# Keys' and values' loads moved from SyncE's program to ScalarE's in a hybrid trunk kernel

### What does this kernel compute?

```python
h = rmsnorm(x, norm_w[l])
proj = jnp.einsum('bsd,dc->bsc', h, w_in[l])            # 2048 x 1024, all branches and gates
...
qkv = jax.nn.silu(causal_dwconv(jnp.concatenate([c_q, c_k, c_v], axis=-1), conv_c[l])).astype(f32)
qc, kc, vc = jnp.split(qkv, (GDN_QK_WIDTH, 2 * GDN_QK_WIDTH), axis=-1)
...
def gated_delta_chunked(q, k, v, log_a, beta):
...
    m = jnp.einsum('bhntk,bhnsk->bhnts', k, kb) * decay_strict
    sol = lax.linalg.triangular_solve(eye + m, rhs, left_side=True, lower=True, unit_diagonal=True)
...
    def step(state, inp):
        e = uc - jnp.einsum('bhlk,bhkv->bhlv', wc, state)
        o = jnp.einsum('bhlk,bhkv->bhlv', qi, state) + jnp.einsum('bhts,bhsv->bhtv', aqk, e)
        state = jnp.exp(gl)[..., None, None] * state + jnp.einsum('bhlk,bhlv->bhkv', ks, e)
...
merged = gates[:, :, 0] * y_a + gates[:, :, 1] * y_b + gates[:, :, 2] * y_c
x = x + jnp.einsum('bsd,de->bse', merged, w_o[l])
```

### What does the change do?

The two steps that load keys and values leave SyncE's list and stand in ScalarE's, with the same semaphore waits and the same places in the plan; their DMAs are issued from ScalarE and so use its queue. The values of the first window of a block stand at place 8 instead of 6.

```diff
--- before.py
+++ after.py
@@ -520,14 +520,14 @@
     if 0 <= v + 1 < dm.win:
         if (v + 1) % 4 == 0:
             put(3, "dve", "sums_spread", (v + 1) // 4)
-        put(5, "sp", "keys_in", v + 1)
+        put(5, "act", "keys_in", v + 1)
         put(7, "pe", "turn_k", v + 1)
         put(7, "act", "norms", v + 1)
         put(8, "dve", "scales", v + 1)
     if ahead:
         put(7, "act", "small_turn", v)
     if 0 <= w + 1 < dm.win:
-        put(6, "sp", "values_in", w + 1)
+        put(8 if (w + 1) % 4 == 0 else 6, "act", "values_in", w + 1)
     return at
 
 
@@ -676,23 +676,6 @@
         p.wait_taken(sp, U.no["i", w])
         sp.dma_start(D["own_h"][2, w - dm.first_own], B["vh"][:]).then_inc(S["v_out"], 16)
 
-    def wait_stored(w, tiles):
-
-        for i in range(CONVED):
-            sp.wait_ge(S["kv_out"][i], 16 * len(range(i, KV * (w // 4) + tiles, CONVED)))
-
-    def keys_in(w):
-        wait_stored(w, Q)
-        if w >= 2:
-            sp.wait_ge(S["kS"], 2 * (w - 1))
-        sp.dma_start(B["kin"][:, w % 2, :, :], D["kv"][0:Q, :, cut(w)].rearrange("t p n -> p t n")).then_inc(S["k_in"][w % 2], 16)
-
-    def values_in(w):
-        wait_stored(w, KV)
-        if w >= 1:
-            sp.wait_ge(S["tv"], 2 * w)
-        sp.dma_start(B["vin"][:], D["kv"][Q:KV, :, cut(w)].rearrange("t p n -> p t n")).then_inc(S["v_in"], 16)
-
     def blocks_out(v):
         sp.wait_ge(S["blocks"], v + 1)
         if v > 0:
@@ -751,7 +734,7 @@
             sp.wait_ge(S["ya_out"][i], 32)
 
     return dict(constants=constants, clear_inverses=clear_inverses, rows_in=rows_in, weights=weights, store_split=store_split, 
-                store_forget=store_forget, store_key=store_key, store_value=store_value, keys_in=keys_in, values_in=values_in,
+                store_forget=store_forget, store_key=store_key, store_value=store_value, 
                 store_kv=store_kv, blocks_out=blocks_out, small_in=small_in, small_out=small_out, turned_in=turned_in, inverse_in=inverse_in, store_z=store_z, store_ya=store_ya,
                 end_own=end_own)
 
@@ -1089,8 +1072,9 @@
 
 def activations(p, act):
 
-    nc, dm, B, S, U, K = p.nc, p.dm, p.buf, p.sem, p.units, p.bank
+    nc, dm, B, S, U, K, D = p.nc, p.dm, p.buf, p.sem, p.units, p.bank, p.dram
     V, Q, H, KT, KV = dm.vh, dm.qh, dm.hh, dm.kt, dm.kv
+    cut = lambda w: slice(w * P, (w + 1) * P)
     fn, eps = nc.scalar.activation, B["eps"][:, 0:1]
     M, N, G = K["M"], K["N"], K["G"]
     four = lambda t, g: t[:, 4 * g:4 * g + 4, :]
@@ -1296,6 +1280,23 @@
             act.wait_ge(S["oW"], v - 1 - dm.first_own)
         fn(four(B["dec"], g), G[g][:], ACT.Exp).then_inc(S["dexp"], 1)
 
+    def wait_stored(w, tiles):
+
+        for i in range(CONVED):
+            act.wait_ge(S["kv_out"][i], 16 * len(range(i, KV * (w // 4) + tiles, CONVED)))
+
+    def keys_in(w):
+        wait_stored(w, Q)
+        if w >= 2:
+            act.wait_ge(S["kS"], 2 * (w - 1))
+        act.dma_start(B["kin"][:, w % 2, :, :], D["kv"][0:Q, :, cut(w)].rearrange("t p n -> p t n")).then_inc(S["k_in"][w % 2], 16)
+
+    def values_in(w):
+        wait_stored(w, KV)
+        if w >= 1:
+            act.wait_ge(S["tv"], 2 * w)
+        act.dma_start(B["vin"][:], D["kv"][Q:KV, :, cut(w)].rearrange("t p n -> p t n")).then_inc(S["v_in"], 16)
+
     def take_v(w):
         if w > 0:
             act.wait_ge(S["solved"], 2 * w)
@@ -1375,7 +1376,7 @@
             p.wait_taken(act, U.no["ax", g - 1])
         fn(B["ac"][:], p.result(u)[:, 0:HALO + dm.own], ACT.Copy).then_inc(free(u), 1)
 
-    return dict(w_high=w_high, take_ba=take_ba, softmax_exp=softmax_exp, softmax=softmax, decay_rates=decay_rates, square_h=square_h, rstd=rstd, split_h=split_h, take_kv=take_kv, first_tap=first_tap, sigmoid_kv=sigmoid_kv, sigmoid=sigmoid,
+    return dict(w_high=w_high, keys_in=keys_in, values_in=values_in, take_ba=take_ba, softmax_exp=softmax_exp, softmax=softmax, decay_rates=decay_rates, square_h=square_h, rstd=rstd, split_h=split_h, take_kv=take_kv, first_tap=first_tap, sigmoid_kv=sigmoid_kv, sigmoid=sigmoid,
                 decay_exp=decay_exp, decay_log=decay_log, decay_cols=decay_cols, sums_high=sums_high, take_forget=take_forget, forget_exp=forget_exp, forget_log=forget_log, forget_key=forget_key,
                 later_exp=later_exp, total_exp=total_exp, take_value=take_value, norms=norms, decays_exp=decays_exp,
                 take_v=take_v, take_w=take_w, take_e=take_e, small_copy=small_copy, small_turn=small_turn, take_q=take_q, states_over=states_over, take_o=take_o, take_ac=take_ac)
```

### Where does the old version spend its time?

One profiled execution on the slowest core, in us unless ns is written; L12 is line 12 of the kernel. 1 busy time (PEld: TensorE's weight loads), 2 busy tenths in 40 slices (PEclk: granted clock), 3 DMA queues, 4 the chain that ended last, 5 costly groups with the idle time before them and its releaser, 6 DMA issues. The chain is left out here.

```text
span 1175.2 us, 21086 instructions; the slowest of 8 cores (1152.2 to 1175.2 us)
## 1 busy us (share of the span) xinstructions
PE 1093.6 (93%) x7678; PEld 870.9 (74%) x7678; DVE 743.9 (63%) x2207; ACT 569.0 (48%) x1403; POOL 101.2 (9%) x105
## 2 busy tenths in 40 slices
PE   2899799799899999999999979989999989999997
PEld 1688677688777788777877858866588847888883
DVE  6887786587878777898678775474455335352221
ACT  4766744567563576575365645334432334454001
POOL 0111200001110001110010101000000021000000
PEclk9999899899999999999999989998999988999999
DMA  8886668745843754772653486474565244444810
GB/s 260 243 241 173 216 178 224 222 147 144 263 152 115 244 152 124 229 233 52 239 172 111 131 265 193 131 244 115 164 197 153 95 160 160 137 139 139 286 36 36
DMA packets 182262, 203.22 MB, mean 173 GB/s; under 512 B 57872, under 2 KB 140560, under 8 KB 182160
## 3 DMA queue, kind: packets, MB, share of 16 engines
q1 hardware_dynamic: 182160, 201.88, 56.2%
HBM read 155.45 MB, written 46.40 MB: 172 GB/s over the span
## 5 line engine op out<-in xcount | busy, mean ns | idle before, releaser
L826 PE MATMUL proj<-kept_h_high,kept_w_split 128*128 128x512 f32 x688 | 233.9, 405 | 0.1
L829 PE MATMUL proj<-kept_w_split,kept_h_high 128*128 128x512 f32 x512 | 180.2, 418 | 14.3 <-DVE kept_SH L1596 7.2
L787 PE MATMUL proj<-kept_xr,kept_w_whole 128*128 128x256 f32 (+1 forms) x768 | 181.2, 388 | 0.0
L787 PEld LDWEIGHTS proj<-kept_xr,kept_w_whole 128*128 128x128 f32 x768 | 144.3, 193 | 19.5
L826 PEld LDWEIGHTS proj<-kept_h_high,kept_w_split 128*128 128x128 f32 x688 | 131.2, 191 | 31.4 <-issue 3.4
L1487 DVE SCALAR_TENSOR_TENSOR states_cv<-states_craw,kept_cols,states_cv 128x256 f32<-128x256 f32 x288 | 122.1, 490 | 33.1 <-ACT states_cv L1175 33.1
L826 PE MATMUL proj<-kept_h_low,kept_w_split 128*128 128x512 f32 x344 | 136.0, 395 | 0.0
L829 PEld LDWEIGHTS proj<-kept_w_split,kept_h_high 128*128 128x128 f32 x512 | 101.4, 198 | 38.3 <-issue 8.6
L1825 POOL TENSOR_TENSOR states_cv<-states_cv,states_craw 128x512 f32<-128x512 f32 x48 | 65.7, 1369 | 644.6 <-ACT states_craw L1183 644.6
L829 PE MATMUL proj<-kept_w_split,kept_h_low 128*128 128x512 f32 x256 | 104.3, 407 | 0.0
L826 PEld LDWEIGHTS proj<-kept_h_low,kept_w_split 128*128 128x128 f32 x344 | 65.8, 191 | 11.7
(11 more groups left out here) (293 smaller groups left out, 1852.5 us busy)
## 6 DMA issues: line engine op xcount, KB each, us to landing
kept_w_split<-split_scratch SPq DMA_DIRECT2D x42, 1024.0 KB, 8.6
kept_w_whole<-w_tiles SPq DMA_DIRECT2D x84, 512.0 KB, 4.9
kept_w_exact<-w_tiles SPq DMA_DIRECT2D x38, 512.0 KB, 8.2
split_scratch<-kept_w_split SPq DMA_DIRECT2D x14, 1024.0 KB, 9.9
kv_scratch<-states_cv SPq DMA_DIRECT2D x48, 256.0 KB, 5.4
kept_xr<-x_turned SPq DMA_DIRECT2D x16, 512.0 KB, 7.2
blocks_scratch<-windows_ak SPq DMA_DIRECT2D x16, 512.0 KB, 4.7
windows_vin<-kv_scratch SPq DMA_DIRECT2D x16, 512.0 KB, 6.5
```

What stands on the lines that cost most here:

```text
L787: x = mm(p.result(u)[:, 0:cols.stop - cols.start], w[:, at, k, :], h[:, k, cols], start=(k == 0), stop=(k == KT - 1))
L826: x = mm(p.result(u)[:, 0:cols.stop - cols.start], w[:, s, k, :], h[:, k, cols], start=start, stop=stop)
L829: x = mm(p.result(u)[:], h[:, k, at:at + P], w[:, s:s + 4, k, :], start=start, stop=stop)
```

### How fast was the old version?

| | |
|---|---|
| time, median of 3 | 1191.24 us (1189.24 to 1192.41) |
| span of the profiled execution, slowest core (core 3) | 1175.2 us |
| spans of the 8 cores in it | 1152.2 to 1175.2 us |
| mean granted TensorE clock of core 3 | 0.972 |
| TensorE matmul busy | 1093.6 us, 93% |
| VectorE busy | 743.9 us, 63% |
| ScalarE busy | 569.0 us, 48% |
| GpSimd busy | 101.2 us, 9% |
| moved by DMA | 203.22 MB, mean 173 GB/s |

### Faster or slower?

Run time went up by 1.8%.

The changed kernel takes 1212.11 us (median of five, 1204.49 to 1215.98), against 1189.24 us (1188.47 to 1192.41) of the kernel before in the same comparison: a ratio of 1.0182, 95% interval 1.0152 to 1.0213. It is 1.8% slower, 23 us, where 1178 us was predicted.

What follows compares the result with a forecast made beforehand. TensorE was taken to bound the recurrence. Of 23 us waiting for keys on the slowest core perhaps 17 go; other cores then setting the time and waits for VectorE leave 13 us off: 1178 us, range 1170 to 1188.

Steps and rivals of the forecast that it cites:

- What bounds the kernel: Recurrence: TensorE sets the pace, busy 515 of 540 us; its largest idle piece is the transposes' wait for keys.
- Where the keys are late: At 829 to 831 us: keys behind four 512 KB weight loads land in 15.6 us; transposes wait 8.1 us.
- That ScalarE reaches the load just behind the products that free the keys' buffer: ScalarE's plan: 48% busy, it arrives just behind those products, so stops are short; 32 issues add 12 us off the path.
- That lateness costs time: SyncE's list: in other places SyncE reaches the keys' load late, waiting elsewhere in its order; no separate size given.
- That a queue of its own takes the keys out from behind the weights: Keys' load on ScalarE: perhaps 17 of 23 us go on the slowest core, only some 5 on core 5.
- the 23 us of waiting: TensorE's keys' transposes waiting for the keys' load on the slowest core: 23.0 us in five waits.
- SyncE's 48.8 us in the keys' wait: SyncE stands 48.8 us waiting for the products that free the keys' buffer, with weights and small transfers behind it.
- The values' later issue at no cost: Values' load issued later: still leaves five half units, more than the 6.5 us of a landing.
- The way to the other side that the prediction named: Sixteen windows: ScalarE takes projection results late, TensorE waits 1 us or more each; about 1197 us; slower overall 0.06.

Runs made afterwards that it cites:

- second comparison: The changed kernel, unedited, run again on the chip of follow-up runs, against the kernel before there: ratio 1.0297 (1.0238 to 1.0355).

### Why was the prediction wrong?

The prediction was 1178 us, 13 us faster; the kernel became 1.8% slower, 1212 us against 1189.

**The cause.** The recurrence runs through windows of 128 rows, four to a block. At the first window of each block (and, with one load fewer, at window 2) SyncE issues a burst of weight loads: one of 512 KB and four of 1 MB, then one more of 1 MB. The keys' 256 KB used to be issued ahead of that last load; in the changed kernel they are issued behind it, since ScalarE reaches its load about 5 us later and SyncE no longer stops there. TensorE's idle time ahead of the keys' transposes, the mean of the 8 cores, shows what the order does:

| kernel | wait for the keys, us | lost up to 900 us in the profiles, mean core, us | time over the kernel before |
|---|---|---|---|
| before | 13.6 | | |
| the change, first and second comparison | 26.5, 32.5 | 16, 24 | 1.8%, 3.0% |
| all on SyncE, keys issued as late as on ScalarE, ahead of the last load | 14.7 | 1 | 0.5% |
| all on SyncE, keys behind the last load | 31.2 | 20 | 1.5% |
| the change, the last load held until the keys have landed | 15.3 | 7 | 1.1% |
| the change, keys' load first of ScalarE's steps | 8.5 | 3 | 1.1% |

The loss up to 900 us is the growing difference of matmul starts against the profile of the kernel before, ahead of the last phase with its lower clock. The order makes the loss with one queue and with two, and lateness without it does not. The mean span grew by 25.5 us with the change in the second comparison and by 6 us in each of the last two rows. What lies behind 900 us in the first comparison is a lower granted clock; whether the change brings it about more often stays open.

Point by point:

- **What bounds the kernel: right.** TensorE sets the pace and the keys' wait was the piece that moves the time. It moved the other way.
- **Where the keys are late: misread.** The prediction took the load at 831 us, behind four 512 KB weight loads, for the one that landed in 15.6 us. That load landed in 7.5 us and TensorE did not wait for it. The 15.6 us and the wait of 8.1 us are of the load at 683 us. The two loads in the kernel before, core 3:

```profile
L688 SPq DMA_DIRECT2D windows_kin<-kv_scratch x1: 612/612/612, 683.4 to 683.4; - x1
  PE M L914: 8.1, 1
DMA to landing us min/median/max: 15.6/15.6/15.6
...
L688 SPq DMA_DIRECT2D windows_kin<-kv_scratch x1: 497/497/497, 831.2 to 831.2; - x1
DMA to landing us min/median/max: 7.5/7.5/7.5
```

  The loads that make TensorE wait are those of windows 0, 2, 4, 8 and 12, each inside a burst of weights; two maxima of a summary had been put down to one event. That SyncE reaches the load late in other places was right for windows 2 (on some cores), 12 and 14 alone.
- **That ScalarE reaches the load just behind the products that free the keys' buffer: this step failed.** At window 4 it issues it 5.5 us behind them, SyncE did so 0.5 us behind. Ahead of the load in ScalarE's list stands its wait for the projection unit that TensorE ends half a unit after these products. SyncE had no such step ahead of it.
- **That lateness costs time: only through the order.** With the keys issued 4.8 us after the products on SyncE, but ahead of the next weights, the kernel took 0.5% more (0.04% to 1.05%): issued later, they landed in 9.8 us instead of 15.3 at window 4. In the change the unit that ScalarE waits for also frees the slot of the next weights, so SyncE, no longer stopped at the keys, issues these first.
- **That a queue of its own takes the keys out from behind the weights: this step failed too.** The prediction left 3 to 6 of the 23 us of waiting for contention with the weights. At window 4 the landing fell only from 15.3 to 12.2 us on core 3, less than the 5 us of later issue. From 311 to 320 us, while these keys and a load of values behind them were in q10, the two queues of the changed kernel shared the engines so (queue: packets, MB, share of the 16 engines' time; core 7):

```profile
q1 hardware_dynamic: 887, 3.08, 85.0%
q10 hardware_dynamic: 946, 0.48, 17.9%
```

  In these 9 us q10 moved 0.48 MB, 53 GB/s of 397: its packets are 512 bytes, those of q1 3.5 KB in the mean, and each queue sent about as many. The Trainium skill, "DMA: Bandwidth & Descriptors", section "Queues, rings and completion order", says that each DMA engine goes round between the queues that have work, a packet at a time; the nearly equal counts of 887 and 946 agree with it. The Trainium skill, "DMA: Bandwidth & Descriptors", section "Issuing engines are not separate DMA queues", says that DMAs issued by different engines run on the same 16 engines and that issuing from several at once saves only the sequencer's time. The rows agree that both queues took time of the same 16 engines, and no version with the keys on ScalarE was faster than the kernel before.
- **SyncE's 48.8 us in the keys' wait were no cost but a brake.** They held the next weights behind the keys. Without them SyncE waits longer at its next steps (163.4 instead of 96.5 us at the stores of keys and values), and TensorE gained nothing.
- **The values' later issue at no cost: not quite.** With the values' load alone on ScalarE the kernel took 0.7% more (0.37% to 0.99%), 6 us of the mean span. How that comes about stays open.
- **The way to the other side that the prediction named** was ScalarE taking results of projections too late for TensorE. TensorE's waits for ScalarE did not grow to anything like it: the largest in the profile after, 7.4 us at the first projections, lies ahead of the first load of keys. The price given there, 1197 us, was also too low.

**The clock makes waits dearer.** The keys' wait grew by 13 us in the profiles and the loss up to 900 us is 16 us; in the second profile of the change it is 19 and 24 us. Behind some of the waits stand stretches at the lower of TensorE's two clocks, 1.2 GHz. In the kernel before, core 3, the transposes of window 4 after an idle time of 3.4 us (ns min/median/max), and those of the same window after 2.2 us in the version with the keys issued as late on SyncE, ahead of the weights:

```profile
L914 PE MATMUL M<-kept_ident,windows_kin x4: 421/421/476, 310.8 to 311.5; 128*128 128x128 f32 x4
...
L915 PE MATMUL M<-kept_ident,windows_kin x4: 273/273/328, 303.3 to 303.6; 128*128 128x128 f32 x4
```

Half of TensorE's busy time in the stretches at 1.2 GHz between 118 and 905 us is what they cost: in the mean core 12.7 us before, 18.2 and 20.2 us in the two profiles of the change, 17.0 us with the keys behind the next weights on SyncE, and 12.6 us with the keys first on ScalarE.

### What carries over to other kernels?

A wait that stops an engine which issues DMAs also orders what it issues behind it. Before a load is moved to another engine's list, write down which transfers stood ahead of it and which behind it, and at what event each is let go: here one event, the end of a projection unit, released the big load on one engine and let the other engine reach the small one. If a small load is urgent among large ones, keep it ahead of them or hold the large ones back; a queue of its own had an eighth of the bandwidth. And pair a longest wait with its own load in the trace before a price is hung on it.

### What did the runs show of the hardware?

- Two queues in competition sent nearly as many packets each (887 and 946 in 9 us of one core), so the queue with 512-byte packets got 13% of the bytes.
- A load of 256 KB queued behind five weight loads landed at about the same time whatever its issue time: issued 4.3 us later after the products, it landed 5.5 us sooner after its issue on one core, 4.0 us sooner in the mean of the cores.
- In the last phase the granted clock of one half of the chip was 0.86 and of the other 0.98 in one execution of one kernel (the change with the keys' load one place earlier on ScalarE), over more than 200 us; the difference of two spans holds such a part and has to be cleared of it before it is explained.
